# One projection tile for the rope key and its swapped features

## The edit

The weights of the rope key are laid side by side with those of its swapped features, 64 columns each, in one projection tile of 128 columns; before, each of the two had a tile of its own in which its 64 columns stood twice. The lower 64 partitions of the one tile `kr` hold the key, the upper 64 the swapped key. VectorE multiplies each half by its table with a 64-partition operation into the lower half of a buffer, and adds the two products twice, once into each half of `KR`. The block of weights is 384 columns wide instead of 512. The tile `krs` is gone from TensorE's order and from the ring of PSUM banks.

```diff
-C_AT = 256
+C_AT = 128
...
-    ('BA', 8, 512), ('BQ', 8, 512), ('KVK', 2, 1024), ('KVV', 2, 1024),
+    ('BA', 8, 384), ('BQ', 8, 512), ('KVK', 2, 1024), ('KVV', 2, 1024),
...
-    return {'BA': ('krs', g), 'BQ': ('alr', g), 'KVK': ('kt', g, 7), 'KVV': ('v', g, 3, 1)}[name]
+    return {'BA': ('kr', g), 'BQ': ('alr', g), 'KVK': ('kt', g, 7), 'KVV': ('v', g, 3, 1)}[name]
...
         T.ring(('kr', g), 'F', F)
         T.tile(('qstat', g), 7)
-        T.ring(('krs', g), 'F', F)
         T.ring(('alr', g), 'F', F)
...
                 proj(('kr', g), wv, 0, rb)
                 stat(('qstat', g), lat_sq, 5 * g + 2, [7, 8, 9])
-                proj(('krs', g), wv, 128, rb)
                 proj(('alr', g), wq, 384, rb)
...
-                                pe.wait_ge(k_rope, kt // 4 + 1)
+                                pe.wait_ge(k_rope, 2 * (kt // 4) + 2)
...
-                e.tensor_tensor(TMP[:, 5, :], T[('kr', g)], T_c, ALU.mult).then_inc(T.empties('kr', g), 1)
-                dve.wait_ge(*T.full('krs', g))
-                e.tensor_tensor(TMP[:, 6, :], T[('krs', g)], T_s, ALU.mult).then_inc(T.empties('krs', g), 1)
+                low, high = slice(0, 64), slice(64, 128)
+                n = dve.step(e.tensor_tensor(TMP[low, 5, :], T[('kr', g)][low, :], T_c[low, :], ALU.mult))
+                e.tensor_tensor(TMP[low, 6, :], T[('kr', g)][high, :], T_s[high, :], ALU.mult).then_inc(T.empties('kr', g), 1)
+                dve.wait_step(n)
                 dve.wait_ge(*T.done('kr', g))
-                dve.wait_ge(*T.done('krs', g))
-                e.tensor_tensor(KR[:, t0:t0 + TG], TMP[:, 5, :], TMP[:, 6, :], ALU.add).then_inc(k_rope, 1)
+                for rows in (low, high):
+                    e.tensor_tensor(KR[rows, t0:t0 + TG], TMP[low, 5, :], TMP[low, 6, :], ALU.add).then_inc(k_rope, 1)
...
-                        dve.wait_ge(k_rope, g + 1)
+                        dve.wait_ge(k_rope, 2 * g + 2)
...
-    mats['BA'] = np.concatenate([kr, kr, krs, krs, w_in[:, 3472:3728]], axis=1)
+    mats['BA'] = np.concatenate([kr, krs, w_in[:, 3472:3728]], axis=1)
```

## The program it belongs to

```python
def apply_rope(x, cos, sin):
    half = x.shape[-1] // 2
    xf = x.astype(jnp.float32)
    x1, x2 = xf[..., :half], xf[..., half:]
    return jnp.concatenate([x1 * cos - x2 * sin, x2 * cos + x1 * sin], axis=-1).astype(x.dtype)
...
    q_g, k_g, v_g, r_g, a_lr, q_lat, kv_lat, gate_logits = jnp.split(h @ w_in, offsets, axis=-1)
...
    c_kv = rms_norm(kv_lat[..., :MLA_KV_RANK], kv_a_norm_g)
    k_rope = apply_rope(kv_lat[..., MLA_KV_RANK:], cos, sin)
...
        s = (jnp.einsum('bhqd,bhkd->bhqk', q_nope[:, :, q0:q1], k_nope[:, :, :q1])
             + jnp.einsum('bhqr,bkr->bhqk', q_rope[:, :, q0:q1], k_rope[:, :q1]))
```

## The kernel as it stood

| | |
|---|---|
| time, median of 3 runs (range) | 1417.53 us (1416.73 to 1437.42) |
| time of the profiled execution | 1413.18 us |
| its span, slowest core (range over cores) | 1411.2 us (1403.5 to 1411.2) |
| TensorE matmul busy | 1311.0 us, 93%, 7919 instructions |
| TensorE weight load busy | 659.8 us, 47% |
| VectorE busy | 745.2 us, 53%, 1362 instructions |
| ScalarE busy | 784.2 us, 56%, 1333 instructions |
| GpSimd busy | 83.4 us, 6% |
| granted TensorE clock, mean of that core | 0.988 |
| chain that ended last | PE 74%, ACT 8%, DVE 7%, issue 7%, DMA 3% |
| weight stream, 153.10 MB | 64.6% of 16 DMA engines |

### Its profile

How to read it: one execution, slowest core, us unless ns; L and a number is a source line. 1 busy time by engine, 2 the same in 40 slices (tenths; PEclk the granted TensorE clock), 3 DMA queues, 4 the chain that set the end, 5 groups by cost and what they waited for, 6 DMA issues and landing times.

```text
span 1411.2 us, 24459 instructions; the slowest of 8 cores (1403.5 to 1411.2 us)
## 1 busy us (share of the span) xinstructions
PE 1311.0 (93%) x7919; PEld 659.8 (47%) x8016; DVE 745.2 (53%) x1362; ACT 784.2 (56%) x1333; POOL 83.4 (6%) x157
## 2 busy tenths in 40 slices
PE   3869999999989999999989999999999999999996
PEld 2334547444444446544434344654443434556455
DVE  6644556544674456626455345663645334656235
ACT  2447677324387675514358667551446767667135
POOL 1000000000000000000000000000000000000000
PEclk9989999999999999999999999999999999999998
DMA  8736979999783967999682396799978117676981
GB/s 159 111 58 96 150 117 168 197 185 184 137 172 78 158 124 121 205 186 183 133 164 83 56 158 120 141 203 183 181 134 150 56 46 129 129 134 118 163 150 60
DMA packets 44537, 193.45 MB, mean 137 GB/s; under 512 B 4992, under 2 KB 9344, under 8 KB 27136
## 3 DMA queue, kind: packets, MB, share of 16 engines
q0 software_dynamic: 23824, 153.10, 64.6%
q1 hardware_dynamic: 20160, 38.35, 8.9%
q10 hardware_dynamic: 432, 0.43, 0.1%
HBM read 329.49 MB, written 15.47 MB: 244 GB/s over the span
## 4 chain that ended last, share of the span: by engine, by line
PE 74%; ACT 8%; DVE 7%; issue 7%; DMA 3%; another core or an unknown queue 1%; DVEq 0%; ACTq 0%; POOL 0%; SPq 0%; POOLq 0%
PE psb L459 53%; PE psb L737 4%; ACT AR L1072 3%; PE psb L482 3%; PE psb L652 3%; PE psb L632 2%; DMA ws<-wstream 2%; PE psb L683 1%; DVE AR L1505 1%; PE psb L630 1%; PE psb L544 1%; PE psb L540 1%; DVE xin L1200 1%; PE psb L596 1%; DMA AR<-x 1%
## 5 line engine op out<-in xcount | busy, mean ns | idle before, releaser
L459 PE MATMUL psb<-Rb,ws 128*128 128x512 bf16 x2036 | 468.7, 381 | 13.6 <-DMA ws<-wstream 6.0
L459 PE MATMUL psb<-AR,ws 128*128 128x512 bf16 (+1 forms) x2403 | 467.8, 346 | 13.6 <-DVE AR L1498 4.2
L459 PEld LDWEIGHTS psb<-AR,ws 128*128 128x128 bf16 x2432 | 236.0, 98 | 226.8 <-issue 27.5
L459 PEld LDWEIGHTS psb<-Rb,ws 128*128 128x128 bf16 x2096 | 203.0, 98 | 257.0 <-issue 28.3
L1112 ACT ACTIVATE TMP<-psb 128x512 f32<-128x512 f32 x128 | 73.8, 602 | 201.9 <-PE psb L459 189.6
L1072 ACT ACTIVATE AR<-psb 128x1024 bf16<-128x1024 f32 (+1 forms) x144 | 139.0, 976 | 51.2 <-PE psb L630 49.4
L1545 POOL DMA_DIRECT2D ws<-wstream x151 | 80.9, 536 | 1271.5 <-PE psb L459 1146.2
L1505 DVE TENSOR_TENSOR AR<-TMP 128x512 bf16<-128x512 f32 x128 | 85.3, 687 | 68.7 <-ACT TMP L1112 68.6
L652 PE MATMUL psb<-AR,V 64*128 64x512 bf16 (+3 forms) x640 | 96.1, 353 | 25.4 <-DVE AR L1449 14.9
L996 ACT ACTIVATE AR<-R 128x256 bf16<-128x256 f32 (+1 forms) x104 | 48.0, 461 | 116.5 <-DVE R L1330 67.4
L632 PE MATMUL psb<-AR,KT 64*128 64x512 bf16 (+3 forms) x640 | 85.1, 349 | 7.1 <-DVE TMP L1438 4.4
(11 more groups left out here) (162 smaller groups left out, 1474.5 us busy)
## 6 DMA issues: line engine op xcount, KB each, us to landing
ws<-wstream POOLq DMA_DIRECT2D x135, 1024.0 KB, 12.7
ws<-wstream POOLq DMA_DIRECT2D x8, 768.0 KB, 10.4
AR<-x_features SPq DMA_DIRECT2D x12, 512.0 KB, 47.4
h_spill<-AR SPq DMA_DIRECT2D x24, 256.0 KB, 22.6
out<-TMP SPq DMA_DIRECT2D x24, 256.0 KB, 3.5
R<-h_spill SPq DMA_DIRECT2D x24, 256.0 KB, 4.2
ws<-wstream POOLq DMA_DIRECT2D x10, 512.0 KB, 10.2
xin<-x SPq DMA_DIRECT2D x6, 512.0 KB, 13.6
```

The lines of the kernel that those rows point to most:

```text
L459: ins = e.matmul(T[key][0:m, 0:cols.stop - cols.start], wv[:, kc, col0:col0 + m], rhs[kc][:, cols], start=(kc == 0), stop=(kc == n - 1))
```

## Forecast, written ahead of the run

TensorE was taken to set the end almost everywhere, but VectorE where the change acts. VectorE's +2.4 us against about -0.9 (weights), -1 (start) and -1.5 (banks) was summed to -1.0: 1416.5 us, range 1412 to 1420.

## Timing with the edit

The kernel needs nearly the same time, 0.28% more.

The changed kernel takes 1419.72 us (median of 18 runs) where the kernel before takes 1416.57 us (median of 18 runs beside them). The ratio is 1.0028, 95% interval 1.0018 to 1.0038: slower by 4.0 us (2.5 to 5.4). The ratio leaves disturbed runs out, so it differs a little from that of the medians. The profiled execution has a span of 1418.9 us; the cores lie between 1405.4 and 1418.9, a wider spread than before.

The account below looks back on a forecast made before the run.

Parts of the forecast that it names:

- The eight matmuls per group give nothing back at the wait: Before the decay rank's copy: TensorE drops 1.7 us of matmuls per group, 7 us over four, and gains none of it.
- VectorE's row grows by 0.6 us per group, 2.4 in all: Before the decay rank's copy: one VectorE operation more ends TensorE's wait 0.6 us later per group, +2.4 us.
- a 64-partition one to cost as much as a whole one: VectorE's row before the copy: a 64-partition operation costs 0.69 us like a whole one, pipelined about 0.6.
- Earlier weights end the 0.54 us wait in group two, with VectorE's share there, -0.9: Group two: weight slots come free 1.7 us or more sooner, removing the 0.54 us wait and VectorE's addition, about -0.9.
- The start, -1: First wait, for the second block: a quarter of a megabyte less is loaded ahead of it, about -1 us.
- The turned banks, -1.5: PSUM ring one tile shorter per group: scores lose waits of 1.97 and 1.13 us, group one gains 1.31; about -1.5.
- Group four's 1.13 us: Second scores of group four: with other banks they lose their 1.13 us wait, part of the banks' -1.5.
- TensorE reaches the same wait 1.7 us sooner: At the decay rank's bank: without `krs` TensorE arrives 1.7 us earlier at a wait that still ends on the copy.
- strongest way to the other side: Start and new banks give nothing; VectorE's extra operations and group one's later scores stand alone: +3.5 us, 1421 us.

Follow-up runs that it names:

- TensorE's part alone: The changed kernel with three whole 128-partition operations on the single tile, key not rotated, for measuring only; 0.9981 of the kernel before, 2.7 us faster.
- VectorE's part alone: The kernel before, both tiles still projected, but each multiplied on 64 partitions and the products added twice; 1.0013 of the kernel before.
- TensorE kept busy: The changed kernel with the projection of the decay rank run twice into its own bank, 32 useless matmuls in all; 0.9999 of the kernel before.

## Review

### Why the prediction was wrong

The prediction was 1416.5 us, a gain of 1 us that does not matter; the kernel became 4.0 us slower. That 1419.72 us still lies inside the stated 1412 to 1420 is the width of the range, not the account behind it. The main cause of the loss is that TensorE, idle for longer at the wait for the decay rank, comes out of it at half clock on some of the cores, which costs about 3 us of the mean core. VectorE's longer row costs 3.8 us, but it was foreseen in kind, and the earlier start, the banks and the weights pay for it with 3.7.

Outside group one the clock falls only when both halves of the change meet. With VectorE's new row alone the kernel took 1.0013 of the time before, with TensorE's part alone 0.9981, with both 1.0028 and, repeated, 1.0032; with the whole change and eight useless matmuls per group that keep TensorE busy before the wait it took 0.9999. That last run keeps VectorE's slower row and still stands 4.1 us below the changed kernel. In the traces the filling removes 3.2 and 2.7 us between the copy of the decay rank and the first exponential. Averaged over the cores and over all runs that the ratios use, the changed kernel, repeated, is 3.3 us above the kernel before and the kernel with the filling 0.7, each to about 0.9: 2.6 us between them, near what the traces give. The slowest core, which sets the time, shows more, and what it has beyond that was not traced to a place.

TensorE's idle time just before the six matmuls, and how often the granted clock fell to 0.5 between the first scaling of c and the first exponential, in groups two to four on eight cores (24 cases):

| kernel | waits, us | at half clock |
|---|---|---|
| before | 0.51 | 0 |
| before, with a fourth whole operation on VectorE | 1.11 | 0 |
| VectorE's part alone | 1.45 | 0 |
| TensorE's part alone | 0.60 and 0.87 | 0 |
| the change, with eight useless matmuls per group | 1.45 | 0 |
| the change, with the banks of before | 0.72 (two cores 0.94) and 1.26 | 5 |
| the change, two traces | 0.72 and 1.70 | 11 and 6 |

Point by point:

- **The eight matmuls per group give nothing back at the wait: right.** With TensorE's part alone the stretch from the first scaling of c to the copy kept its 29.6 us over four groups. The 7 us of work turned into waits, in the changed kernel 0.72 us for the PSUM bank of `kr` and 1.70 us for the copy in each of groups two to four, where the kernel before waited 0.51.
- **VectorE's row grows by 0.6 us per group, 2.4 in all: the mechanism right, the size wrong.** It grew by 0.95, 3.8 us in all. The step that was mis-sized is "a 64-partition one to cost as much as a whole one": its duration does, 0.68 us, but the next operation started 0.70 to 0.72 us after it instead of 0.60. One more whole operation in the kernel before cost 0.60 us per group. The Trainium skill, VectorE: DVE Perf Modes, section "Two Vector instructions with no wait between them", states that an operation whose inputs or output start in another quadrant of 32 partitions than the ones before it is held until these have finished. The traces agree: the second product reads the upper half, the second addition writes it, the copy goes back to partition 0, and these three steps carry 0.10 to 0.12 us more each, 0.35 together. No run here has 64-partition operations that stay in one half, so the width itself is not excluded as the reason.
- **Earlier weights end the 0.54 us wait in group two, with VectorE's share there, -0.9: partly right.** The wait for weights is gone, but VectorE's row is in front of it and shows in full, so the term can only be the wait itself: from the copy to the first exponential group two fell by 0.30 us on the mean core in the kernel with TensorE kept busy. The wait had stood on three of the eight cores.
- **The start, -1: right in direction, too small.** The first scaling of c came at 40.2 to 40.4 us in the three traces with the wide block of weights and at 36.9 to 38.4 in the five with the narrow one, 2.7 us sooner on the mean.
- **The turned banks, -1.5: too large.** The three waits that it names sum to -1.8 and not to -1.5. Where no clock was lost, group one's first exponential came 1.6 us later, a little more than said (17.55 against 19.18 us after the copy, the lowest core each), and group three's 2.3 sooner on the mean core. Group four's 1.13 us never was a gain: the second scores do start without a wait, but the first exponential stays at 16.3 us after the copy and the last one starts 83.4 us after the first. That wait lay beside ScalarE's work and not on the path. Banks and weights sum to -1.0 us from the copy to the first exponential, kernel with TensorE kept busy against the kernel before; the two traces also differ in how many cores lost the clock in group one, three against four.
- **The clock: missing.** This is the step that failed. The prediction counted a longer wait as free as long as its end did not move ("TensorE reaches the same wait 1.7 us sooner"). It cost 3.2 us in the first trace of the change and 2.7 in the second. On one core in group three 14 matmuls ran in a stretch of 4 us at a mean granted clock of 0.71, behind a stretch with 1.59 us of work; in the same stretches of the kernels with TensorE's part alone and with the filling 20 and 21 ran at full clock, behind 2.5 us of work. The Trainium skill, TensorE: Matmul & The Clock Gate, section "Part 1: The HAM clock gate", says "the default state is throttled, and activity releases the throttle". The traces agree: the clock fell where TensorE had idled longest. By that rule the prediction could have had a rival; it had none.

The terms, in us of the mean core: VectorE +3.8, banks and weights -1.0, clock +3.2 in the first trace and +2.7 in the second, start -2.7 as the mean of the traces; together +3.3 and +2.8. The mean core of the repeated runs is 3.3 us slower. Single traces differ by more than that, the two of the change by 4.6 us, most of it in the start and the rest. With VectorE's row alone the trace has 3.6 us more up to the first exponentials, and the mean core of its runs was 2.6 slower; that difference was not traced. The "strongest way to the other side" of the prediction, in which the start and the banks give nothing and VectorE's row and group one's later scores stand alone, named 1421 us and came near the time (its two parts, 2.4 and 1.3, sum to 3.7 and not to the 3.5 that it gave). That was luck: the start did gain, and the loss has another cause.

What stays open: why some cores lose the clock at this wait and others, with the same waits, do not. In groups two to four it was 11 of 24 cases in one trace of the change and 6 of 24 in the other. Group one is different: all its cores lose the clock in the changed kernel, but so do all of them with TensorE's part alone (waits of 2.13 and 0.87 us there), and four did in the kernel before, so that there the clock does not need both halves. Of the 3.2 and 2.7 us, 1.15 and 1.58 are in group one. That the filled-in matmuls act through the clock and not through the release of a weight slot, which they also delay by 1.7 us, is read from the traces: TensorE waited for no weights after the start in the changed kernel, and the clock differs. With TensorE's part alone the slots come free as early as in the changed kernel, and the clock stayed full in groups two to four. A run that moves the slot's release alone was not made.

### What to carry to other kernels

Work taken from an engine that waits right after it is not always free to take away. Here 32 matmuls less made TensorE idle longer; that did no harm by itself (0.9981), but on top of a VectorE row that was 0.95 us longer per group the clock fell, and 32 useless matmuls were worth 4 us. Before halving a tile, look at what ends the next wait and keep that row short. Narrow operations that move data between partition halves should be priced from start to start, in the order in which they run, and not by their duration.

### What the runs showed of the hardware

- TensorE at half clock after a thin stretch: six matmuls of 512 columns took 2.72 us where they take 1.46. Waits of 1.45 us in one piece, or of 0.60 and 0.87 us, were followed by full clock in all 24 cases of each kernel; waits of 0.72 and 1.70 us were followed by half clock in 11 and 6 of 24, and of 0.72 and 1.26 us in 5 of 24. The same waits in the same program do not always bring it.
- A 64-partition operation of VectorE on 512 columns lasts 0.68 us, as a 128-partition one does, and where the partition half changes from one operation to the next the overlap of 0.1 us between them is lost.
